# Prompt attention with its two key chunks laid into one row of 128: 64x64 score tiles, half the transposes

## The chip, the cores and the metric

The program runs on all 8 cores of one Trainium2 chip, the same code on each, with no traffic between cores. The metric is the device time in microseconds of the slowest core. TensorE does the matrix products and the transposes into PSUM, VectorE and ScalarE read PSUM, GpSimd does a few small sums, and SyncE (SP) issues nearly all DMAs.

## The reference, cut to what matters

One layer of a decoder: an mLSTM branch and a sliding-window attention branch on the same normalised input, merged by gates, then a squared-ReLU MLP. The prompt has 1024 tokens, and each core owns 128 of them (and 8 new tokens of one sample). The part that the change touches is the attention of the own 128 tokens: 16 heads of 64 channels, 4 key/value heads, each shared by 4 query heads.

```python
def swa_prompt(q, k, v, sinks):        # WINDOW = 128
    ...                                # blocks of 128 queries read their own and the previous block's keys
    diff = qpos[:, :, None] - kpos[:, None, :]
    mask = (diff >= 0) & (diff < WINDOW) & (kpos[:, None, :] >= 0)
    o = sink_attend(qb, band(k), band(v), mask[:, None, None], sinks)

def sink_attend(q, k, v, mask, sinks):
    s = einsum('...kgqd,...ksd->...kgqs', q, k) * (A_HD ** -0.5)
    s = where(mask, s, -inf)
    mx = maximum(max(s, axis=-1), sk)              # sk: a learned logit per head
    p = exp(s - mx[..., None])
    den = sum(p, axis=-1) + exp(sk - mx)
    return einsum('...kgqs,...ksd->...kgqd', p / den[..., None], v)
```

For query t (0 to 127 in its block) the mask leaves keys s > t of the previous block and keys s <= t of the own block: 128 in all, and each position s of a row of 128 belongs to one block or the other.

## The kernel before

Everything is float32. A core first makes the normalised inputs and the keys of all earlier tokens (it has up to 7 blocks of 128 before its own), then multiplies its own tokens by 26 weight blocks of 1024 x 256 (`block_products`, L680), with the prior state (`outer_products`, L721, and `prior_state`, L734), the attention and the mLSTM steps between them, and then runs the output projection and the MLP over the remaining weight blocks.

The order of the work is written out by hand in `make_order`: one list that every engine walks through, each picking its own part of every entry. Small steps are laid between large ones, so that TensorE has a large product to do while other engines read what the small step left in PSUM:

```python
    steps = ["A1 0", "S1", "A2 0", "A1 1", "A3 0", "A2 1", "A1 2", "A3 1", "A2 2", "A1 3", "A3 2", "A2 3", "S2", "A3 3",
             "S3", "N", "M1", "M2"]
    for s in [("b", 9)] + [("U", d) for d in range(KT)]:
        order += [("x", steps.pop(0)), s]
    for h in range(MH):
        order += [("x", steps.pop(0)), ("C", h), ("x", steps.pop(0)), ("b", AT["mv", h])]
```

So TensorE runs A1 0, block 9, S1, U 0, A2 0, U 1, A1 1, U 2, A3 0, U 3, A2 1, U 4, A1 2, U 5, A3 1, U 6, A2 2, U 7, A1 3, C 0, A3 2, a block, A2 3, C 1, S2, a block, A3 3. U is 21 products of 512 columns (L721), C eight products (L734). Attention step n (0 to 3) handles four heads: two query heads of each of two key/value heads, whose channels lie in the lower and the upper 64 partitions.

- A1 (`att_scores`, L813): scores of 128 queries against 256 keys (previous block, then own) into two PSUM banks, `aux[0]` and `aux[1]`, one for each half of the partitions. VectorE (`att_max`, L1507) adds the mask `amask` and takes the row maximum in one instruction for each head, then some small operations (L1515 to L1517); ScalarE (`att_exps`, L1154 and L1156) takes four exponentials with their sums; VectorE (`att_divide`, L1521 to L1523) divides. `DIVIDE` puts the division at the large product that follows the A1.
- A2 (`att_turn`, transposes at L577): eight 128x128 transposes of the probabilities into both banks. ScalarE copies them into `pT` (two copies, recorded at L1046).
- A3 (`att_values`, L830): values times `pT`, four products, into `aux[0]`; ScalarE copies the result into `bT`.

A semaphore, `aux_read`, counts the steps whose PSUM banks have been read. TensorE waits for it at the beginning of every small step (`aux_step`): the banks of the step before must be free. Before A2 n TensorE waits for `at_prob` (the division). Besides, VectorE's part of the steps A2 0 to A3 1 begins with a slice subtraction for a later U (`slice_lo`, L1325), which waits for ScalarE's `slice_hi`, which waits for an earlier U to be finished. Loads of weight blocks are issued by SP in a fixed order, each when the slot it goes to has been used up (L554).

Of the kernel before, what the change touches and what calls it, by code (L numbers as in the profile page):

```python
# [23 lines left out]
ALU = mybir.AluOpType  # L24
# [4 lines left out]
P = 128  # L29
# [3 lines left out]
TP = SEQ // CORES  # L33
TS = 8
# [4 lines left out]
MH, DK, DV = 4, 128, 256  # L39
VA = DV + 1  # L40
NKV, GRP, HD = 4, 4, 64
HPAIR = NKV // 2
WIN = 128
FF = 4096
EPS = 1e-6
BIG = 1e30
# [39 lines left out]


_W = [("g_in", KT), ("g_mlp", KT), ("g_fin", KT), ("mnorm", KT), ("ident", P), ("ltri", P), ("utri", P), ("cmask", P),
      ("amask", 2 * P), ("wmask", TS), ("smask", WIN + TS), ("negid", MH), ("sel", 2 * MH), ("bias", 2 * MH), ("sink_b", 16),
      ("sink_s", 1), ("valid", NPRI * MH), ("vneg", NPRI * MH), ("sm_b", MH), ("sm_c", 1)]  # L90
CST, NCST = {}, 0
for _name, _n in _W:
# [113 lines left out]
def build_program(nc):  # L206
# [26 lines left out]
    with es:  # L233
# [5 lines left out]
        sb = alloc_in(es)  # L239
# [7 lines left out]
        aux = [es.enter_context(nc.psum_tensor(f"aux{n}", [P, 512], F32)) for n in range(2)]  # L247
# [3 lines left out]
        def c(name, rows=P):  # L251
            at, n = CST[name]
            return cst[0:rows, at:at + n]
# [7 lines left out]
        akT = sb("akT", [P, HPAIR, 2 * P + TS])  # L261
# [8 lines left out]
        wg_raw = sb("wg_raw", [P, KT, COLT])  # L270
        with ExitStack() as s:
            junk = alloc_in(s)("junk", [P, D])
        prob = sb("prob", [P, GRP, 2 * P])
        with ExitStack() as s:
            pT = alloc_in(s)("pT", [P, 2, GRP * P])
        rows = sb("rows", [P, (NPRI + 2) * P])
# [3 lines left out]
        y_smp = sb("y_smp_sb", [P, YS_C])  # L280
        nt_row = sb("nt_row", [P, TO])
        neghalf = sb("neghalf", [P, 2 * MH])
        w_exp = sb("w_exp", [P, MH, P])
        w_exp_s = sb("w_exp_s", [P, TS])
        wgt_s = sb("wgt_s", [P, TW])
        k_s = sb("k_s", [P, MH, TW])
# [29 lines left out]
        st = sb("st", [P, 8, MH])  # L316
# [7 lines left out]
        aqT = sb("aqT", [P, KT, TO])  # L324
# [102 lines left out]
        aux_made, aux_read = sem("aux_made"), sem("aux_read")  # L427
# [58 lines left out]
        def bc_t(v, n):  # L486

            return v.unsqueeze(2).broadcast_to([v.shape[0], v.shape[1], n])
# [84 lines left out]
        def _(pe):  # L573
            mm = nc.tensor.matmul

            def tr(out, in_, rows):
                return nc.tensor.transpose(out, in_, c("ident", rows)[:, 0:rows])  # L577
# [228 lines left out]
            def att_scores(n):  # L806
                p, g0 = n // 2, 2 * (n % 2)
                if n == 0:
                    pe.wait_ge(act_out, AT["aq", 3] + 1)
                for g in range(2):  # L810
                    for half in range(2):
                        at = slice(HD * half, HD * half + HD)
                        last = mm(aux[half][:, g * 2 * P:(g + 1) * 2 * P], aqT[at, p * GRP + g0 + g, 0:TP],  # L813
                                  akT[at, p, 0:2 * P], start=True, stop=True)
                return last

            def att_turn(n):
                pe.wait_ge(at_prob, n + 1)
                for kb in range(2):
                    for x in range(GRP):  # L820
                        last = tr(aux[kb][:, x * P:(x + 1) * P], prob[:, x, kb * P:(kb + 1) * P], P)
                return last

            def att_values(n):
# [211 lines left out]
        def _(act):  # L1036
# [8 lines left out]
            def copy(out, in_, **kw):  # L1045
                return nc.scalar.activation(out, in_, ACT.Copy, **kw)  # L1046
# [21 lines left out]
            def made(name):  # L1068
                act.wait_ge(made_of(name), AUX_AT[name] + 1)
# [90 lines left out]
            def aux_step(name):  # L1160
                key, *arg = name.split()
                n = int(arg[0]) if arg else 0
                if key == "G1":
                    gate_logs()
                elif key == "G4":
                    gate_exps()
                elif key == "PK":
                    made(name)
                    copy(akT[:, :, 0:P], aux[0][:, 0:HPAIR * P].rearrange("p (a t) -> p a t", a=HPAIR))\
                        .then_inc(aux_read, 1)  # L1170
                elif key == "AN":
                    made(name)
                    copy(vk_own[:, :], aux[0][:, :])
                    copy(vk_smp[:, :], aux[1][0:TS, :]).then_inc(aux_read, 1)
                elif key == "N":
                    made(name)
                    copy(Cst[:, :, DV:VA], aux[0][:, 0:MH].unsqueeze(2)).then_inc(aux_read, 1)
                elif key == "A1":
                    att_exps(n)
                elif key == "A2":  # L1180
                    made(name)
                    for kb in range(2):
                        ins = copy(pT[:, kb, :], aux[kb][:, :])
                    ins.then_inc(aux_read, 1)
                elif key == "A3":
                    made(name)
                    j = (n // 2) * GRP + 2 * (n % 2)
                    copy(bT[:, j:j + 2, 0:TP], aux[0][:, 0:2 * P].rearrange("p (g t) -> p g t", g=2)).then_inc(aux_read, 1)
                elif key == "S1":
                    act.wait_ge(ss_max, 1)  # L1190
                    nc.scalar.activation(sst[:, 3:4], sst[:, 3:4], ACT.Exp)
                    nc.scalar.activation(sp[:, :], sp[:, :], ACT.Exp, bias=sst[:, 2:3], scale=ATT_SCALE,
                                         accum_out=sst[:, 4:5]).then_inc(ss_exp, 1)
                elif key == "S2":
                    made(name)
                    copy(spT[:, :], aux[0][:, 0:P])
                    copy(spTn[:, :], aux[1][0:TS, 0:P]).then_inc(aux_read, 1)
                elif key == "S3":
                    made(name)
                    copy(bT[:, :, TP:TO], aux[0][:, 0:KT * TS].rearrange("p (j t) -> p j t", j=KT)).then_inc(aux_read, 1)  # L1200
                elif key == "V0":
                    made(name)
                    for x in range(2):
                        ins = copy(vn[:, 2 * x:2 * x + 2, 0:DV], aux[x][:, :].rearrange("t (h c) -> t h c", h=2))
                    ins.then_inc(aux_read, 1)
                elif key == "V1":
                    made(name)
                    copy(vs[:, 0:DV], pri[0][:, 0:DV]).then_inc(smp_read, 1)
# [82 lines left out]
        def _(dve):  # L1291
# [36 lines left out]
            def made(name):  # L1328
                dve.wait_ge(made_of(name), AUX_AT[name] + 1)
# [168 lines left out]
            def sinks_of(n):  # L1498
                p, g0 = n // 2, 2 * (n % 2)
                return c("sink_b").rearrange("t (v g) -> t v g", g=GRP)[:, 2 * p:2 * p + 2, g0:g0 + 2]  # L1500

            def att_max(n):
                made(f"A1 {n}")
                for half in range(2):
                    for g in range(2):
                        x = 2 * half + g
                        ins = nc.vector.tensor_tensor_reduce(  # L1507
                            out=prob[:, x, :], in0=aux[half][:, g * 2 * P:(g + 1) * 2 * P], in1=c("amask"), scale=1.0,
                            scalar=-BIG, op0=ALU.add, op1=ALU.max, accum_out=st[:, 0, x:x + 1])
                ins.then_inc(aux_read, 1)  # L1510
                dve.wait_ge(aux_read, AUX_AT[f"A1 {n}"] + 1)

                def two(x):
                    return st[:, x, :].rearrange("t (v g) -> t v g", g=2)
                link(stt(two(1), two(0), ATT_SCALE, sinks_of(n), ALU.mult, ALU.max))  # L1515
                nc.vector.tensor_scalar(st[:, 2, :], st[:, 1, :], -1.0, None, ALU.mult)
                tt(two(3), sinks_of(n), two(1), ALU.subtract).then_inc(at_max, 1)  # L1517

            def att_divide(n):
                dve.wait_ge(at_exp, n + 1)  # L1520
                link(tt(st[:, 5, :], st[:, 4, :], st[:, 3, :], ALU.add))  # L1521
                link(nc.vector.reciprocal(st[:, 5, :], st[:, 5, :]))
                tt(prob[:, :, :], prob[:, :, :], bc_t(st[:, 5, :], 2 * P), ALU.mult).then_inc(at_prob, 1)  # L1523

            def smp_softmax():
                made("S1")
# [59 lines left out]
            def aux_step(name):  # L1586
# [9 lines left out]
                    gate_spread()  # L1596
                elif key == "A1":
                    att_max(n)
                elif key == "S1":
                    smp_softmax()  # L1600
                elif key == "M1":
# [29 lines left out]
                elif key == "Q7":  # L1631
# [6 lines left out]
                    dve.wait_ge(smp_read, AUX_AT["Q7"] + 1)  # L1638
                    stt(hT[:, :, :], sig[:, 0, :, :], 1.0, hT[:, :, :], ALU.add, ALU.mult).then_inc(h_gated, 1)

            dve.wait_ge(first_in, 16)
            dve.wait_ge(half_x_in, 16)
            gain(0, LOW_K, half_x_gain)
# [177 lines left out]
def constants(core, norm_attn, norm_mlp, norm_final, mlstm_norm, b_gate, sinks, state_m):  # L1821
# [3 lines left out]
    def put(name, v):  # L1825
        at, n = CST[name]
        out[:, at:at + n] = v
# [3 lines left out]
    put("ltri", s > t)  # L1831
    put("utri", s <= t)
    put("cmask", np.where(t >= s, BIG, -BIG))
    put("amask", np.concatenate([np.where((t > s) & (core > 0), 0.0, -BIG), np.where(t <= s, 0.0, -BIG)], axis=1))
    w, new, q = np.arange(WIN)[None, :], np.arange(TS)[None, :], s % TS
    put("smask", np.concatenate([np.where(w > q, 0.0, -BIG), np.where(new <= q, 0.0, -BIG)], axis=1))
    put("wmask", np.where((s % TW < TS) & (np.arange(TS)[None, :] >= s % TW), BIG, -BIG))
# [62 lines left out]
```

## Time and profile before

| | us |
|---|---|
| median of three runs | 396.23 |
| lowest of the three | 396.16 |
| profiled execution, its own time | 397.53 |
| span of its slowest core (core 2) | 395.7 |
| spans of the eight cores | 393.5 to 395.7 |
| TensorE busy in the span | 379.0 |
| VectorE, ScalarE, GpSimd busy | 116.9, 91.7, 17.7 |

The profile is of one execution, read on the slowest core. PE is TensorE's products, PEld its weight loads, DVE is VectorE, ACT ScalarE, SPq the queue of SyncE. A busy time is the time in which an engine had an instruction running; records of TensorE overlap, so a record's own length is longer than the time from one to the next. The chain of waits is followed back from the last instruction to what released it. Times within the run are from the start of the span.

### The profile page before, as it was taken

Reading aid. Unit: us, or ns where it says so; the run is one execution under the profiler, and the core shown is the slowest. Engines: PE = TensorE matmul, PEld = TensorE weight load, DVE = VectorE, ACT = ScalarE, POOL = GpSimd, SP = SyncE. Lnnn points to the kernel's source line nnn. Section 1 sums busy time; section 2 is a strip of 40 time slices with the busy share of each in tenths; the row PEclk is TensorE's granted clock in tenths of the full one; section 3 lists DMA queues with packets and bytes.
Section 4 is the critical chain, followed back from the end, with each engine's and each line's share of the span. In section 5 each row is a group of like instructions: output and inputs, shape, how many; then the busy total and the mean of one; then the engine's idle time right before and its main releaser. Section 6 shows DMA issues by size and latency. Waiting matters only on the chain.

```text
span 395.7 us, 6647 instructions; the slowest of 8 cores (393.5 to 395.7 us)
## 1 busy us (share of the span) xinstructions
PE 379.0 (96%) x2912; PEld 346.2 (87%) x2912; DVE 116.9 (30%) x284; ACT 91.7 (23%) x206; POOL 17.7 (4%) x33
## 2 busy tenths in 40 slices
PE   1899989999999999999999999999999999999995
PEld 1677769899987777798998899999999999999994
DVE  0564330158943332300103342212621220000102
ACT  1453383125534534321121200122000000101101
POOL 1000001006500000000000100000000000000000
PEclk9999999999999999999999999999999999999999
DMA  7999058337880000592597467999989898891001
GB/s 154 322 275 341 28 214 287 141 108 219 250 277 0 2 0 0 150 330 108 185 322 238 147 207 248 313 335 340 332 294 279 282 302 270 265 305 48 2 2 66
DMA packets 14417, 79.03 MB, mean 200 GB/s; under 512 B 2692, under 2 KB 3092, under 8 KB 6324
## 3 DMA queue, kind: packets, MB, share of 16 engines
q1 hardware_dynamic: 14244, 78.34, 61.0%
q8 instruction: 23, 0.38, 0.4%
q10 hardware_dynamic: 144, 0.26, 0.2%
q14 instruction: 6, 0.05, 0.0%
HBM read 76.61 MB, written 2.23 MB: 199 GB/s over the span
## 4 chain that ended last, share of the span: by engine, by line
PE 90%; DMA 5%; SPq 2%; DVE 1%; issue 1%; DVEq 0%; ACT 0%
PE pair L680 55%; PE pri L721 10%; DMA xt_raw<-x_prior_t 5%; PE pair L694 4%; PE pri L734 4%; PE pri L613 3%; PE aux L577 2%; PE pri L705 2%; PE pri L602 1%; PE aux L813 1%; PE aux L830 1%; PE pair L613 1%; SPq L509 1%; SPq L512 1%; PE aux L741 0%
## 5 line engine op out<-in xcount | busy, mean ns | idle before, releaser
L680 PE MATMUL pair<-xn,slot_a 128*128 128x136 f32 x736 | 89.3, 281 | 0.0
L680 PEld LDWEIGHTS pair<-xn,slot_a 128*128 128x128 f32 x736 | 86.5, 190 | 2.0 <-issue 1.9
L589 PE MATMUL pri<-wk_raw,xt_raw 128*128 128x256 f32 x64 | 16.3, 416 | 9.7 <-DMA wk_raw<-blocks 9.2
L589 PEld LDWEIGHTS pri<-wk_raw,xt_raw 128*128 128x128 f32 x64 | 13.0, 207 | 12.7 <-issue 8.6
L680 PE MATMUL pair<-xn,slot_d 128*128 128x136 f32 x192 | 23.1, 280 | 0.0
L1123 ACT ACTIVATE sq<-x 128x272 f32<-128x272 f32 x3 | 1.3, 430 | 94.0 <-DVE x L1378 94.0
L680 PEld LDWEIGHTS pair<-xn,slot_d 128*128 128x128 f32 x192 | 22.5, 190 | 0.2 <-issue 0.2
L721 PE MATMUL pri<-kw_hi,xd_hi 128*128 128x512 f32 x56 | 22.7, 405 | 0.0
L721 PE MATMUL pri<-kw_lo,xd_hi 128*128 128x512 f32 x56 | 21.9, 391 | 0.0
L721 PE MATMUL pri<-kw_hi,xd_lo 128*128 128x512 f32 x56 | 21.8, 390 | 0.0
L680 PE MATMUL pair<-xn,slot_e 128*128 128x136 f32 x160 | 19.3, 280 | 0.0
L680 PEld LDWEIGHTS pair<-xn,slot_e 128*128 128x128 f32 x160 | 18.8, 190 | 0.3 <-issue 0.3
L1373 DVE SCALAR_TENSOR_TENSOR hx<-pair,ms_row 128x272 f32<-128x272 f32 x14 | 6.2, 442 | 35.4 <-PE pair L680 35.3
L1102 ACT ACTIVATE sig<-pair 128x272 f32<-128x272 f32 x12 | 4.8, 398 | 48.4 <-PE pair L680 48.4
L680 PE MATMUL pair<-xn,slot_c 128*128 128x136 f32 x128 | 15.5, 279 | 0.0
L680 PE MATMUL pair<-hid,slot_a 128*128 128x136 f32 x128 | 15.2, 279 | 0.0
L680 PEld LDWEIGHTS pair<-xn,slot_c 128*128 128x128 f32 x128 | 15.1, 190 | 0.0
L680 PEld LDWEIGHTS pair<-hid,slot_a 128*128 128x128 f32 x128 | 15.0, 190 | 0.0
L734 PE MATMUL pri<-slot_a,ut 128*128 128x256 f32 x64 | 14.8, 384 | 0.0
L734 PEld LDWEIGHTS pri<-slot_a,ut 128*128 128x128 f32 x64 | 11.8, 190 | 2.2 <-issue 0.7
L1378 DVE TENSOR_TENSOR x<-pair,x 128x272 f32<-128x272 f32 x3 | 1.3, 442 | 41.7 <-PE pair L680 41.7
L721 PEld LDWEIGHTS pri<-kw_hi,xd_hi 128*128 128x128 f32 x56 | 10.5, 188 | 3.5 <-issue 1.4
(352 smaller groups left out, 554.2 us busy)
## 6 DMA issues: line engine op xcount, KB each, us to landing
slot_a<-blocks SPq DMA_DIRECT2D x33, 1024.0 KB, 6.6
slot_d<-blocks SPq DMA_DIRECT2D x10, 1024.0 KB, 8.0
slot_e<-blocks SPq DMA_DIRECT2D x8, 1024.0 KB, 7.3
slot_c<-blocks SPq DMA_DIRECT2D x5, 1024.0 KB, 7.8
xnat<-x_prior SPq DMA_DIRECT2D x7, 512.0 KB, 13.8
slot_k<-blocks SPq DMA_DIRECT2D x3, 1024.0 KB, 7.0
slot_n<-blocks SPq DMA_DIRECT2D x3, 1024.0 KB, 6.7
xt_raw<-x_prior_t SPq DMA_DIRECT2D x5, 512.0 KB, 14.0
```

The lines of the kernel that those rows point to most:

```text
L509: sp_q.dma_start(dst, xpT_d[j][:, ks, :]).then_inc(count or xp_in[j], 16)
L512: sp_q.dma_start(wk_raw[:, n, at], blocks_d[n][:, at]).then_inc(count, 16)
L577: return nc.tensor.transpose(out, in_, c("ident", rows)[:, 0:rows])
L589: last = mm(pri[j % 2][:, blk * WC:(blk + 1) * WC], xt_raw[:, j, k, :], wk_raw[:, blk, k * WC:(k + 1) * WC], start=(k == 0), stop=(k == KT ...
L613: last = mm(out, x[:, j, k, :], wk_hi[:, :, k * WC:(k + 1) * WC], start=False, stop=(x is xt_lo and k == KT - 1))
L680: last = mm(pair[e % 2][:, u, 0:TO], w[:, at:at + P], x[:, k0 + k, :], start=(first and k == 0), stop=(final and k == KT - 1))
L694: last = mm(pair[e % 2][:, u, 0:TO], weights(b)[:, at:at + P], hid[:, i, :], start=(i == 0), stop=(i == FF // P - 1))
L705: last = mm(pri[n][:, 0:WC], x6[:, k, :], weights(b)[:, k * WC:(k + 1) * WC], start=(k == 0), stop=(k == KT - 1))
L721: last = mm(pri[d % 2][:, :], x[:, j, :], w[:, j, :], start=(j == 0 and m == 0), stop=(j == NPRI - 1 and m == 2))
L734: last = mm(pri[h % 2][:, 0:DV], ut[:, k, h * DK:(h + 1) * DK], weights(b)[:, k * WC:(k + 1) * WC], start=(k == 0), stop=(k == KT - 1))
L1102: nc.scalar.activation(sig[:, n, us, :], out, ACT.Tanh, scale=0.5).then_inc(act_out, 1)
L1373: stt(hx[:, :, :], out, 0.0, by_row(ms_row), ALU.max, ALU.mult).then_inc(dve_out, 1)
```

## The change

The scores are now made in 64x64 tiles of the array: for each head and each half of the queries, the 192 keys that this half can see (queries 0 to 63: keys 0 to 191 of the 256; queries 64 to 127: keys 64 to 255). On VectorE two copies take the own block's scores out of PSUM into `prob`, now 128 wide, and two predicated copies lay the previous block's scores over them wherever s > t (mask `older`). Maxima (with a mask that is zero but on core 0), exponentials and division then work on 128 instead of 256 positions, A2 turns four matrices instead of eight, into one bank, and VectorE, instead of ScalarE, empties it: two products with the masks `ltri` and `utri` part the turned row again into `pT` of the previous and of the own block. A3 is as it was. A memset of the last quarter of `aux[1]` is put at VectorE's start. `prob` and `w_exp` share the place that `prob` had.

```diff
-      ("amask", 2 * P), ("wmask", TS), ("smask", WIN + TS), ...
+      ("older", P), ("nobody", P), ("wmask", TS), ("smask", WIN + TS), ...
...
-        prob = sb("prob", [P, GRP, 2 * P])
+        prob = sb("prob", [P, GRP, P])
+        w_exp = sb("w_exp", [P, MH, P])
...
                 for g in range(2):
                     for half in range(2):
                         at = slice(HD * half, HD * half + HD)
-                        last = mm(aux[half][:, g * 2 * P:(g + 1) * 2 * P], aqT[at, p * GRP + g0 + g, 0:TP],
-                                  akT[at, p, 0:2 * P], start=True, stop=True)
+                        for q in (0, QH):
+                            last = mm(aux[half][q:q + QH, g * 2 * P + q:g * 2 * P + q + QH + P],
+                                      aqT[at, p * GRP + g0 + g, q:q + QH], akT[at, p, q:q + QH + P], start=True, stop=True)
...
             def att_turn(n):
                 pe.wait_ge(at_prob, n + 1)
-                for kb in range(2):
-                    for x in range(GRP):
-                        last = tr(aux[kb][:, x * P:(x + 1) * P], prob[:, x, kb * P:(kb + 1) * P], P)
+                for x in range(GRP):
+                    last = tr(aux[0][:, x * P:(x + 1) * P], prob[:, x, :], P)
...
-                elif key == "A2":                      # on ScalarE
-                    made(name)
-                    for kb in range(2):
-                        ins = copy(pT[:, kb, :], aux[kb][:, :])
-                    ins.then_inc(aux_read, 1)
...
             def att_max(n):
                 made(f"A1 {n}")
+                both = [(prob[:, 2 * half:2 * half + 2, :], aux[half][:, :].rearrange("t (g b s) -> t g b s", g=2, b=2))
+                        for half in range(2)]
                 for half in range(2):
-                    for g in range(2):
-                        x = 2 * half + g
-                        ins = nc.vector.tensor_tensor_reduce(
-                            out=prob[:, x, :], in0=aux[half][:, g * 2 * P:(g + 1) * 2 * P], in1=c("amask"), scale=1.0,
-                            scalar=-BIG, op0=ALU.add, op1=ALU.max, accum_out=st[:, 0, x:x + 1])
+                    out, scores = both[half]
+                    ins = nc.vector.tensor_copy(out, scores[:, :, 1, :])
+                link(ins)
+                for half in range(2):
+                    out, scores = both[half]
+                    ins = nc.vector.copy_predicated(out, older.broadcast_to([P, 2, P]), scores[:, :, 0, :])
                 ins.then_inc(aux_read, 1)
                 dve.wait_ge(aux_read, AUX_AT[f"A1 {n}"] + 1)
+                for x in range(GRP):
+                    ins = nc.vector.tensor_tensor_reduce(
+                        out=prob[:, x, :], in0=prob[:, x, :], in1=c("nobody"), scale=1.0, scalar=-BIG, op0=ALU.add,
+                        op1=ALU.max, accum_out=st[:, 0, x:x + 1])
+                link(ins)
...
-                tt(prob[:, :, :], prob[:, :, :], bc_t(st[:, 5, :], 2 * P), ALU.mult).then_inc(at_prob, 1)
+                tt(prob[:, :, :], prob[:, :, :], bc_t(st[:, 5, :], P), ALU.mult).then_inc(at_prob, 1)
...
+                elif key == "A2":                      # on VectorE
+                    made(name)
+                    for kb, keep in enumerate((c("ltri"), c("utri"))):
+                        ins = tt(by_head(pT[:, kb, :]), by_head(aux[0][:, :]),
+                                 keep.unsqueeze(1).broadcast_to([P, GRP, P]), ALU.mult)
+                    ins.then_inc(aux_read, 1)
...
+            nc.vector.memset(aux[1][:, 3 * P:], 0.0)
```

`link` gives an instruction a semaphore and makes VectorE wait for it before the next one.

## Rows read from the trace of the kernel before

**Rows 1.** The page: busy shares; slices of TensorE's granted clock.

```profile
PE 379.0 (96%) x2912; PEld 346.2 (87%) x2912; DVE 116.9 (30%) x284; ACT 91.7 (23%) x206; POOL 17.7 (4%) x33
...
PEclk9999999999999999999999999999999999999999
```

**Rows 2.** TensorE's waits, whole run (total us, times, longest), first and last.

```profile
PE pri L589 <- DMA wk_raw<-blocks: 9.2, 2, 8.7
...
PE pri L589 <- DVE xt_raw L1303: 0.5, 1, 0.5
```

**Rows 3.** Busy us of PE, PEld, DVE, ACT, POOL; clock; DMA share; GB/s.

```profile
108.00:186.00 78.00, 78.00 (x461) 63.44 (x460) 22.17 (x72) 28.22 (x77) 0.33 (x3) 1.00 0.33 113
```

**Rows 4.** Waits of the loads' queue: total us, times, longest.

```profile
SPq L554 <- PE pair L680: 216.5, 51, 12.8
```

**Rows 5.** Chain of waits by time (start us, us, what), 100 to 190.

```profile
108.81 1.06 PE aux L813 x8
...
119.19 0.87 PE aux L577 x8
...
124.85 1.06 PE aux L813 x8
...
130.90 1.02 PE aux L830 x8
...
165.09 1.02 PE aux L830 x8
...
170.01 0.87 PE aux L577 x8
```

**Rows 6.** Timeline of L813 and L841: start us, us, records merged.

```profile
124.78 0.19 PEld L813 LDWEIGHTS aux<-akT,aqT 64*128 64x128 f32 x2 [0.35 <-issue]
124.78 0.49 PE L813 MATMUL aux<-akT,aqT 64*128 64x256 f32 x2
...
124.78 0.30 PEld L813 LDWEIGHTS aux<-akT,aqT 64*128 64x128 f32 x4 [0.35 <-issue]
...
125.10 0.81 PE L813 MATMUL aux<-akT,aqT 64*128 64x256 f32 x6
...
125.32 0.60 PE L813 MATMUL aux<-akT,aqT 64*128 64x256 f32 x4
...
113.71 0.33 PE L841 MATMUL aux<-ckT,qsm 64*32 64x128 f32 x4
```

**Rows 7.** Groups by shape, VectorE, then ScalarE: busy us, mean ns.

```profile
L1507 DVE CUSTOM_DVE_ANT_0 prob<-aux,cst_sb 128x256 f32<-128x256 f32 x16 | 5.8, 420 | 10.3 <-PE aux L813 10.3
L1523 DVE TENSOR_TENSOR prob<-prob,st 128x1024 f32<-128x1024 f32 x4 | 4.9, 1224 | 0.1
...
L1334 DVE RECIPROCAL rt_row<-rt_row 128x136 f32<-128x136 f32 x2 | 2.0, 1004 | 10.4 <-ACT rt_row L1246 10.0 <-ACT rt_row L1280 0.4
...
L1613 DVE TENSOR_TENSOR kwo<-aux,ex 128x512 f32<-128x512 f32 x1 | 0.7, 692 | 2.8 <-PE aux L577 2.8
...
L1527 DVE CUSTOM_DVE_ANT_0 sp<-aux,cst_sb 128x136 f32<-128x136 f32 x1 | 0.3, 291 | 0.0
...
L1156 ACT ACTIVATE prob<-prob,st 128x256 f32<-128x256 f32 x16 | 7.9, 493 | 0.0
...
L1046 ACT ACTIVATE pT<-aux 128x512 f32<-128x512 f32 x8 | 4.3, 594 | 0.6 <-PE aux L577 0.6
...
L1192 ACT ACTIVATE sp<-sp,sst 128x136 f32<-128x136 f32 x1 | 0.4, 394 | 0.0
```

**Rows 8.** Timeline of VectorE: start us, us, idle before.

```profile
120.79 1.09 DVE L1325 TENSOR_TENSOR xd_lo<-xnat,xd_hi 128x896 fp32r<-128x896 f32 x1 [3.05 <-ACT xd_hi L1046]
...
127.46 0.42 DVE L1507 CUSTOM_DVE_ANT_0 prob<-aux,cst_sb 128x256 f32<-128x256 f32 x1
...
161.49 0.42 DVE L1507 CUSTOM_DVE_ANT_0 prob<-aux,cst_sb 128x256 f32<-128x256 f32 x1 [9.47 <-PE aux L813]
...
166.06 1.22 DVE L1523 TENSOR_TENSOR prob<-prob,st 128x1024 f32<-128x1024 f32 x1
```

More of the change, by code:

```diff
@@ L43 @@
 WIN = 128
+QH = P // 2
 FF = 4096
@@ L88 @@
 _W = [("g_in", KT), ("g_mlp", KT), ("g_fin", KT), ("mnorm", KT), ("ident", P), ("ltri", P), ("utri", P), ("cmask", P),
-      ("amask", 2 * P), ("wmask", TS), ("smask", WIN + TS), ("negid", MH), ("sel", 2 * MH), ("bias", 2 * MH), ("sink_b", 16),
+      ("older", P), ("nobody", P), ("wmask", TS), ("smask", WIN + TS), ("negid", MH), ("sel", 2 * MH), ("bias", 2 * MH), ("sink_b", 16),
       ("sink_s", 1), ("valid", NPRI * MH), ("vneg", NPRI * MH), ("sm_b", MH), ("sm_c", 1)]
@@ L282, in build_program @@
         neghalf = sb("neghalf", [P, 2 * MH])
-        w_exp = sb("w_exp", [P, MH, P])
         w_exp_s = sb("w_exp_s", [P, TS])
@@ L1500, in sinks_of @@
                 return c("sink_b").rearrange("t (v g) -> t v g", g=GRP)[:, 2 * p:2 * p + 2, g0:g0 + 2]
+            older = c("older").bitcast(mybir.dt.int32).unsqueeze(1)
             def att_max(n):
                 made(f"A1 {n}")
+                both = [(prob[:, 2 * half:2 * half + 2, :], aux[half][:, :].rearrange("t (g b s) -> t g b s", g=2, b=2))
+                        for half in range(2)]
                 for half in range(2):
-                    for g in range(2):
-                        x = 2 * half + g
-                        ins = nc.vector.tensor_tensor_reduce(
-                            out=prob[:, x, :], in0=aux[half][:, g * 2 * P:(g + 1) * 2 * P], in1=c("amask"), scale=1.0,
-                            scalar=-BIG, op0=ALU.add, op1=ALU.max, accum_out=st[:, 0, x:x + 1])
+                    out, scores = both[half]
[4 more added lines that the diff above has]
+                    ins = nc.vector.copy_predicated(out, older.broadcast_to([P, 2, P]), scores[:, :, 0, :])
                 ins.then_inc(aux_read, 1)
                 dve.wait_ge(aux_read, AUX_AT[f"A1 {n}"] + 1)
+                for x in range(GRP):
[3 more added lines that the diff above has]
+                link(ins)
                 def two(x):
@@ L1833, in constants @@
     put("cmask", np.where(t >= s, BIG, -BIG))
-    put("amask", np.concatenate([np.where((t > s) & (core > 0), 0.0, -BIG), np.where(t <= s, 0.0, -BIG)], axis=1))
+    put("older", t > s)
+    put("nobody", np.where((t > s) & (core == 0), -BIG, 0.0))
     w, new, q = np.arange(WIN)[None, :], np.arange(TS)[None, :], s % TS
```

## The prediction

> **What bounds the kernel now.** I read the busy shares first, then TensorE's waits, then the chain of waits in order of time, and only then single stretches. TensorE is busy for 379.0 of 395.7 us, at the granted clock of 2.4 GHz, nine tenths or more of full speed in every slice [rows 1]; no other engine passes 30%. Its waits over the whole run are four, from 9.2 us for the first key weights, the only one for a transfer, down to 0.5 us [rows 2]. Between 108 and 186 us, where the changed attention runs, it is busy 78.00 of 78.00 us [rows 3]. The queue that loads the weights waits 216.5 us in total for TensorE to free a slot [rows 4], while TensorE waits for no weights after the start. So in this stage and behind it a microsecond taken from TensorE's stream comes off the end, and one added to another engine costs nothing until TensorE stands waiting for its result.
>
> The chain of that stage [rows 5] is TensorE alone, and each attention step has a length there: the scores (L813) 1.06 us, the turns (L577) 0.87 us, the values (L830) 1.02 us. Each comes four times, and the four of a kind differ by nothing in the second decimal.
>
> **What the change removes on TensorE.** The turns: eight transposes take 0.87 us, 0.109 each, so four fewer give back 0.435 us, four times: **1.74 us**. They are the same instructions on the same shapes, so this term is firm; I bound it by 1.6 and 1.75.
>
> The scores: four products of 64 x 128 weights and 256 columns become eight of 64 x 64 and 192 columns. The trace shows two records for each product. The score rows [rows 6] show records in pairs: two weight loads and two products stand at 124.78, and the next pairs of products begin at 125.10 and 125.32; the two halves of the heads run beside each other, in the upper and lower 64 rows of the array. Four rounds of two take 1.06 us; a round of 256 columns is 0.22 us (from 125.10 to 125.32), so 0.88 us are rounds and 0.18 us are paid once for going in and out. After the change there are 16 records. If all four quadrants run together, there are again four rounds, of 192 columns, 0.165 us each: 0.66 + 0.18 = 0.84 us, a gain of 0.22 us. If only two run together, there are eight rounds: 1.32 + 0.18 = 1.50 us, a loss of 0.44 us. The nearest row is that of the sample scores, L841: four products of 64 x 32 tiles start within one stretch of 0.05 us, and all four are done 0.33 us after the first began; two of them share a row half with different data streaming through it [rows 6]. That is the property in question, so I take four together: 4 x 0.22 = **0.88 us** (bounds: +1.0 with faster loads of 64 weight columns, -1.76 with two together).
>
> Here the Trainium skill speaks against the change: "TensorE: Matmul & The Clock Gate", Part 3 (Packing small matmuls), says that weight loads overlap running products only where their row groups differ, and two of the new tiles share each row half. By that rule the sum would be the one of the third rival. The score rows speak otherwise already: four weight loads are over at 125.08 while the first two products, in the same two row halves, run to 125.27 [rows 6].
>
> **What it moves and adds elsewhere.** All of this lies beside TensorE unless a deadline is missed.
>
> *Reading the scores (VectorE).* Today four masked maxima read the two banks, 0.42 us each [rows 7], and free them. After, two copies and two predicated copies of 128 x 256 come first. I price a copy at 0.42, as the reading of the same 256 scores. A predicated copy stands nowhere in the trace: from below 0.42, the same elements read from PSUM; from above the slowest operation there per element, the reciprocal of 136 elements in 1.00 us, so 1.9 us for 256. It is an element-wise pass with three operands like the masked maxima, so I take 0.42 and keep 1.9 for the range. The wait between copies and predicated copies is about 0.1. The banks are then free 4 x 0.42 + 0.1 = 1.8 us after the start instead of 1.5. What waits for that is the next auxiliary step on TensorE. In A1 1, VectorE begins at 127.46, behind the slice subtraction [rows 8], and is done at 129.3; the values step stands at 130.90 on the chain, less the 0.22 of the shorter scores: 1.4 us to spare, and the same in A1 2. In A1 3 it begins at 161.49 and is done at 163.3, against 165.09 [rows 5, 8]: 1.8 us to spare, and A1 0, which also has products of another kind between it and the next step, gets the same.
>
> *Maxima, exponentials, division.* Four maxima over 128 elements now follow, at the 0.29 us of the sample maximum with 136 [rows 7], overlapped to about 0.22: +0.9 with a wait of 0.1. The four exponentials get 128 elements instead of 256: the sample's 136 took 0.39 against 0.49, so -0.4 together. The division shrinks from 1024 elements (1.22 us) to 512 (0.69): -0.5. With +0.3 from the reading the probabilities come about 0.4 us later than now. The tightest turn is A2 3: its division starts at 166.06, ends at 167.28, and the turns stand at 170.01 [rows 5, 8]. About 2.3 us remain.
>
> *Emptying the turned banks moves from ScalarE to VectorE.* Two ScalarE copies of 0.59 us per step leave [rows 7]; nothing waited for ScalarE there, so this gains nothing. VectorE gets two products with a mask, 128 x 512 from PSUM, at 0.69 each. The new wait on VectorE is for the turns. Queued behind it in A2 0 are the next slice subtraction and the next score reading, and neither can start before TensorE's outer products that follow the turns have ended. Ahead of it stands the slice subtraction that ends at 120.79 + 1.09 = 121.88 [rows 8]; with 1.4 us behind it the banks are free at 123.3. TensorE wants them for A1 1, at 124.85 less 0.44: 1.1 us to spare, the same in A2 1; in A2 2 and A2 3 VectorE is idle. Cover enough, and if it were gone each missed microsecond would cost its whole length.
>
> *The rest.* One memset of 128 columns ahead of VectorE's wait for the first inputs: hidden by the 9.2 us wait for the key weights [rows 2]. The masks take as many columns as the one they replace. No load is added; those that wait for a freed slot start earlier with TensorE.
>
> **Sum.** 1.74 + 0.88 = 2.6 us. The profiled execution took 397.53 us (span 395.7 and 1.8 around it) and would take 394.9. The median of the runs, 396.23, lies 1.3 lower; the same difference puts it at **393.6 us**.
>
> **Rivals.**
> 1. *Two tiles together, not four.* For it: the scores now run in pairs. Against it: L841's four. The scores then lose 4 x 0.44 = 1.76, and the turns' 1.74 are eaten: 396.2 us, no change.
> 2. *Slower: VectorE's predicated copies hold the score banks.* Their place is every A1; TensorE waits at S1, A3 0, A3 1 and A3 2. With the spare times above (1.8, 1.4, 1.4, 1.8) it decides from a predicated copy of about 1.1 us, and the gain of 2.6 is gone at 1.55 us (two copies late by 2.25: stalls of 0.45 + 0.85 + 0.85 + 0.45). At the upper bound, 1.9 us, late by 3.0: 1.2 + 1.6 + 1.6 + 1.2 = 5.6, so 396.2 - 2.6 + 5.6 = 399.2 us. Against it: the passes over 512 and 1024 elements cost no more per element than the masked maxima, only the reciprocal lies out [rows 7].
> 3. *Loads of the same row half don't overlap its products.* Each of the four rounds would pay a weight load; the loads of two score tiles take 0.19 us [rows 6]. 4 x (0.165 + 0.19) + 0.18 = 1.6 us against 1.06, four times a loss of 0.54, so 396.2 - 1.74 + 2.16 = 396.6 us. Against it: the overlap that the score rows show. This is what the page named above would make of it.
> 4. *The gain doesn't reach the end*, because weights or the first loads set it. Against: no wait of TensorE for weights [rows 2, 4]. 396 us.
>
> **How the numbers follow.** The forecast gets 0.80, the first rival 0.08, the second 0.06, the third 0.03, the fourth 0.03. The predicted time is the forecast's, 393.6. Its own range, with a gain of 2.3 to 2.8 (turns 1.6 to 1.75, scores 0.7 to 1.0) and an estimate of 0.9 us either way for repeats (the two lowest runs are 0.07 apart, the profiled one 1.3 above the median), is 392.5 to 394.8. To hold eight in ten it must also take in part of the cases at 396: 392.4 to 396.3. Two per cent, about what a measurement of this kernel can tell from no change, is 7.9 us. Neither the whole of the turns and scores (4 x (1.06 + 0.87) = 7.7 us) nor the second rival's upper bound reaches that: faster 0.01, within 0.97, slower 0.02.
>
> **What would show it.** Right: in the chain of waits four score entries of about 0.84 us and four turn entries of about 0.44; score records starting in fours; no wait of TensorE between 108 and 186 us; two ScalarE reads fewer and two VectorE products of about 0.69 us more per step, over before the next scores. Wrong: score entries of 1.5 us or more (rivals 1 and 3: records in pairs for the first, gaps with loads in them for the third); predicated copies above 1.1 us with TensorE waiting ahead of S1 or the values (rival 2); shorter entries with an unchanged end (rival 4).

## The result and the profile after

The changed kernel takes **393.91 us** (median of four runs, 393.73 to 394.18) against 396.23 us for the kernel before (median of three, 396.16 to 396.56): a ratio of 0.994, with a 95% interval of 0.992 to 0.9959. It is faster by 2.3 us, clear of the noise and far inside two per cent; the forecast was 393.6 us and a gain of 2.6. The profiled execution took 393.94 us, with a span of 392.1 us on core 1.

A fourth run of the kernel before took 468.02 us and is left out, and in the runs of the experiments many cores had a lower mean granted clock than the others (mostly 0.92), so that below only cores at 0.99 or more are compared.

The chain of waits in order of time (start us, us, what), kernel after, from the first scores to the prior norms (L804), the first step that belongs to neither attention nor its neighbours; lines moved by one or two:

```profile
108.05 0.81 PE aux L815 x16
...
118.18 0.44 PE aux L578 x4
118.61 4.79 PE pri L722 x21
123.40 0.81 PE aux L815 x16
124.21 4.98 PE pri L722 x21
129.19 1.02 PE aux L831 x8
...
157.53 0.81 PE aux L815 x16
158.34 0.06 issue
158.40 3.69 PE pri L735 x16
162.09 1.02 PE aux L831 x8
...
167.02 0.44 PE aux L578 x4
...
185.25 0.79 PE aux L804 x8
```

The same view of the kernel before had 1.06 and 0.87 us where 0.81 and 0.44 (once 0.43) now stand [rows 5], and the values are unchanged at 1.02. There is one entry that was not there: 0.06 us of "issue" behind the last scores, with the state products (L735, before L734) after it at 3.69 us instead of 3.65. To measure the stage I take the time from the first score entry to the prior norms. In the chain it is 185.25 - 108.05 = 77.20 us. Before, the two ends of it, and the last scores with the state products behind them, are

```profile
108.81 1.06 PE aux L813 x8
...
160.37 1.06 PE aux L813 x8
161.44 3.65 PE pri L734 x16
...
188.68 0.79 PE aux L803 x8
```

or 79.87 us. The stage gave back **2.67 us**, and the median of the runs 2.3. This length is a sharp measure: read from the first records of the two steps it is 79.77 to 79.79 us on all eight cores before and 77.10 to 77.12 after, while the spans of the cores scatter by 1.5 us and more. That scatter lies ahead of the stage: the first scores begin at 106.65 to 108.75 us before and at 106.17 to 107.98 after. From there to the end of the program's last product it is 282.37 to 282.39 us on the eight cores before and 279.70 to 279.72 after, so the 2.67 us reach the end whole.

Inside a score entry, kernel after: the timeline of one stretch (start us, us, records merged), products first, loads behind.

```profile
123.01 0.39 PE L722 MATMUL pri<-kw_hi,xd_lo 128*128 128x512 f32 x1
123.33 0.39 PE L815 MATMUL aux<-akT,aqT 64*64 64x192 f32 x4
...
123.33 0.21 PEld L815 LDWEIGHTS aux<-akT,aqT 64*64 64x64 f32 x8 [0.35 <-issue]
...
123.33 0.56 PE L815 MATMUL aux<-akT,aqT 64*64 64x192 f32 x8
```

Four products start together at 123.33 and run 0.39 us; all eight loads of the first two rounds are over at 123.54, while those four still run in the same row halves. The first eight products are over at 123.89, so a round adds 0.17 us. That is four quadrants at once, and loads beside products of their own row half. The ends of products are modelled in this profile, but the length of the entry says the same: it is 0.81 us, where the third rival's sum, with a load paid in every round, has 1.6. The sentence of the Trainium skill that the prediction weighed ("TensorE: Matmul & The Clock Gate", Part 3: weight loads overlap running products only where the row groups differ) does not hold for these tiles.

VectorE's new groups in the stage, kernel after (busy us, mean ns | idle before):

```profile
L1608 DVE TENSOR_TENSOR pT<-aux,cst_sb 128x512 f32<-128x512 f32 x8 | 5.1, 684 | 5.6 <-PE aux L578 5.6
L1514 DVE CUSTOM_DVE_ANT_0 prob<-prob,cst_sb 128x128 f32<-128x128 f32 x16 | 3.7, 287 | 0.1
...
L1510 DVE COPY_PREDICATED prob<-cst_sb,aux 128x256 f32<-128x256 int32 x8 | 3.1, 440 | 0.1
L1506 DVE COPY prob<-aux 128x256 f32<-128x256 f32 x8 | 3.0, 417 | 4.9 <-PE aux L815 4.9
...
L1529 DVE TENSOR_TENSOR prob<-prob,st 128x512 f32<-128x512 f32 x4 | 2.8, 692 | 0.1
```

The predicated copy, which had no row before, costs 0.44 us, next to the 0.42 that was taken and far from the bound of 1.9. TensorE has no wait in the stage that ends on VectorE; its waits over the whole run are two of the old ones, at the start:

```profile
PE pri L590 <- DMA wk_raw<-blocks: 9.6, 1, 9.6
PE pair L642 <- issue: 1.7, 1, 1.7
```

### The profile page after: what moved, and what is told of

Same layout as the page of the kernel before. It is cut to its first block, busy times and chain, and to the rows that moved or that the text cites. A ratio compares the mean times of both kernels' runs of the same rounds, so it can differ in the third digit from the quotient of the medians.

```text
span 392.1 us, 6696 instructions; the slowest of 8 cores (390.6 to 392.1 us)
## 1 busy us (share of the span) xinstructions
PE 376.3 (96%) x2928; PEld 344.7 (88%) x2928; DVE 124.2 (32%) x309; ACT 85.6 (22%) x198; POOL 17.7 (5%) x33
## 4 chain that ended last, share of the span: by engine, by line
PE 96%; DMA 2%; issue 1%; DVE 0%; SPq 0%; DVEq 0%; ACT 0%
PE pair L681 56%; PE pri L722 10%; PE pri L590 4%; PE pair L695 4%; PE pri L614 4%; PE pri L735 4%; DMA wk_raw<-blocks 2%; PE pri L603 2%; PE pri L706 2%; PE aux L578 1%; PE aux L831 1%; PE pair L614 1%; PE aux L633 1%; PE aux L815 1%; PE aux L742 0%
## 5 line engine op out<-in xcount | busy, mean ns | idle before, releaser
L590 PEld LDWEIGHTS pri<-wk_raw,xt_raw 128*128 128x128 f32 x64 | 13.9, 219 | 12.0 <-issue 9.6
L735 PE MATMUL pri<-slot_a,ut 128*128 128x256 f32 x64 | 14.7, 383 | 0.1
L735 PEld LDWEIGHTS pri<-slot_a,ut 128*128 128x128 f32 x64 | 11.8, 190 | 2.2 <-issue 0.8
```

What stands on the lines that cost most here:

```text
L590: last = mm(pri[j % 2][:, blk * WC:(blk + 1) * WC], xt_raw[:, j, k, :], wk_raw[:, blk, k * WC:(k + 1) * WC], start=(k == 0), stop=(k == KT ...
L735: last = mm(pri[h % 2][:, 0:DV], ut[:, k, h * DK:(h + 1) * DK], weights(b)[:, k * WC:(k + 1) * WC], start=(k == 0), stop=(k == KT - 1))
```

## The experiments

The theory: the turns and the scores each shorten TensorE's stream by themselves, their gains add up and reach the end, and VectorE's additional work is hidden by 1.25 us or more of spare time at each place, as read from the trace of the changed kernel. The rivals: only one of the two pays; the tiles work only in the order in which they were written; VectorE is already at the edge. Each run is read by its stage as above (chain times of one core).

| kernel | scores, turns (us) | stage (us) | to before | to changed |
|---|---|---|---|---|
| before | 1.06, 0.87 | 79.87 | | +2.67 |
| changed | 0.81, 0.44 | 77.20 | -2.67 | |
| turns only | 1.06, 0.44 | 78.12 | -1.75 | +0.92 |
| scores only | 0.81, 0.87 | 78.95 | -0.92 | +1.75 |
| query half outermost | 0.82, 0.44 | 77.24 | -2.63 | +0.04 |
| tiles of 32 | 0.70, 0.44 | 76.87 | -3.00 | -0.33 |
| predicated copies twice | 0.81, 0.44 | 77.20 | -2.67 | 0.00 |
| predicated copies five times | 0.85, 0.44 | 82.93 | +3.06 | +5.73 |
| masks three times | 0.81 to 0.88, 0.44 | 80.86 | +0.99 | +3.66 |
| tiles of 32, late wait | 0.70, 0.44 | 76.67 | -3.20 | -0.53 |
| changed, again | 0.81, 0.44 | 77.19 | -2.68 | -0.01 |

In the row of the five-fold copies 0.85 is the length of the two score entries that the chain shows, A1 0 and A1 3; there it leaves TensorE for VectorE at their end.

Whole runs came out above their expected times: 394.80 and 395.98 us for the copies made twice and 394.90 for the changed kernel again (393.9 expected), 399.74 for the masks three times (397.2), 396.14 for the scores alone (395.4). The kernel before, beside the copies and the masks, was up as well, at 396.88 to 400.17 us. So the verdicts go by the stage.

**The turns alone, and the scores alone.** The first puts the old scores into the changed kernel:

```diff
-                        for q in (0, QH):
-                            last = mm(aux[half][q:q + QH, ...], aqT[at, ..., q:q + QH], akT[at, p, q:q + QH + P], ...)
+                        last = mm(aux[half][:, g * 2 * P:(g + 1) * 2 * P], aqT[at, p * GRP + g0 + g, 0:TP],
+                                  akT[at, p, 0:2 * P], start=True, stop=True)
```

> The changed kernel with the scores put back: four products of 64x128 tiles and 256 keys per step, everything else as changed. Theory (both parts lie on TensorE's chain and add): score entries 1.06 us, turn entries 0.44 us, so the time is 396.4 - 4 x 0.43 = 394.7 us (394.9 from the changed kernel's 393.9 + 4 x 0.25). Rival (only the tiles give the gain, the turns were hidden): 396.4. Rival (the turns give it all): 393.9.

The second makes the same edit the other way round in the kernel before, with the memset of `aux[1]`. It was run twice, and its entries are read from the second run.

> The kernel before with the scores alone changed to 64x64 tiles with 192 keys (the masked maxima then read some columns that no product wrote; the mask drops them). Theory: score entries 0.81 us, turn entries 0.87 us as before, 396.4 - 4 x 0.25 = 395.4 us. Rival (the tiles gain nothing by themselves): 396.4.

> The kernel before with the scores alone in 64x64 tiles, again, to read its entries at the full granted clock: 0.81 us for the scores, 0.87 us for the turns, 396.4 - 1.0 = 395.4 us. Rival (the tiles gain nothing by themselves): 396.4.

The chain of the turns alone (core 7), and under it that of the scores alone (second run, core 2):

```profile
108.11 1.06 PE aux L814 x8
...
118.50 0.44 PE aux L578 x4
...
186.23 0.79 PE aux L804 x8
```

```profile
108.87 0.81 PE aux L815 x16
...
118.99 0.87 PE aux L578 x8
...
160.48 0.06 issue
160.54 3.69 PE pri L735 x16
...
187.82 0.79 PE aux L804 x8
```

Turns -1.75, scores -0.92, together -2.67: the two add up to the whole, and neither was hidden. In whole spans the same order shows less sharply: the mean of the cores was 392.4 us for the turns alone against 394.3 for the kernel before beside it, and 393.0 and 393.2 for the two runs of the scores alone against 394.3 and 394.2. The scores' four entries gained 4 x 0.25 = 1.0, but the stage 0.08 less, and the 0.06 us of "issue" with the longer state products (3.69 for 3.65) stand here too, without the other half of the change.

**The query half outermost.** In the changed kernel four neighbours in program order are four quadrants. Here two are:

```diff
-                for g in range(2):
-                    for half in range(2):
-                        ...
-                        for q in (0, QH):
+                for q in (0, QH):
+                    for g in range(2):
+                        for half in range(2):
```

> The changed kernel with the loops of the scores turned: the query half is outermost, so that four products for queries 0 to 63 come first, and two neighbours use two quadrants instead of four neighbours four. If products start in program order, two run together: eight rounds of 0.163 us, 1.5 us for each score entry, 393.9 + 4 x 0.69 = 396.7 us, the first rival's time. If TensorE picks among the waiting products whatever quadrant is free: 0.81 us and 393.9.

The entries are 0.82 us. A short stretch of the timeline of TensorE, core 0:

```profile
123.62 0.41 PE L815 MATMUL aux<-akT,aqT 64*64 64x192 f32 x4
```

Still four start together, within 0.04 us. A record does not name its quadrant; that the third and fourth are the fifth and sixth products of the program is read from the length of the entry. Started in program order, the eight products would need six rounds of 0.163 us at the least, an estimated 1.1 us with the 0.16 once, and not 0.82. TensorE takes a later product when its quadrant is free. The first rival was thus further off than I had it: the pairs of the old scores were not a matter of order but of there being only two tiles in the array.

**Tiles of 32.** The same step once more:

```diff
-QH = P // 2
+QH = P // 4
...
-                        for q in (0, QH):
+                        for q in range(0, P, QH):
```

> The changed kernel with query tiles of 32 instead of 64, each against the 160 keys that it can see: sixteen products per step in eight tiles of 64x32. If eight run together: four rounds of 160 columns, 0.136 us each, and 0.16 us once: 0.70 us for a score entry instead of 0.81, 393.9 - 4 x 0.11 = 393.5 us. Rival (weight loads set the pace, at 0.02 to 0.03 us for one of 32 columns as the sample scores show, so 0.16 to 0.26 for a round of eight): 0.80 to 1.2 us, 393.9 to 395.5.

The entries are 0.70 us as expected, so eight tiles run together and loads do not set the pace. But the stage gained 0.33 us and not 0.44. The chain of core 0 around the last scores says why:

```profile
154.95 0.02 issue
154.97 0.70 ACT ut L1047
155.67 0.14 issue
155.80 3.69 PE pri L735 x16
```

Here the last scores have left the chain. Behind the last outer products ScalarE reads their bank into `ut` for 0.70 us, and the first state product (L735) waits for that slice. The scores of A1 3 lie between the two and were this wait's cover: 1.06 us hid it, 0.81 us just does not (the 0.06 us of "issue"), and 0.70 us leaves 0.17 open. In the changed kernel itself the reading is

```profile
157.57 0.69 ACT L1047 ACTIVATE ut<-pri,cst_sb 128x512 f32<-128x512 f32 x1 [4.54 <-PE pri L722]
```

It ends at 158.26, and the first state product starts 0.14 us later, at 158.40: the same 0.14 us as in the chain above.

**Predicated copies twice and five times.** They write the same values again:

```diff
+                for again in range(2):          # 5 in the other
+                    if again:
+                        link(ins)
                     for half in range(2):
                         out, scores = both[half]
                         ins = nc.vector.copy_predicated(out, older.broadcast_to([P, 2, P]), scores[:, :, 0, :])
```

> The changed kernel with each pair of predicated copies done twice (the second writes the same values). The score banks come free 0.8 us later. By the spare times read from the changed trace (2.2 us in A1 0, 1.55 in A1 1 and A1 2, 1.85 in A1 3) nothing waits: 393.9 us. Rival (VectorE is already on the path): up to 4 x 0.8 more, 397.1.

> The changed kernel with each pair of predicated copies done five times, so that the score banks come free 3.2 us later, as if one copy took 2 us. The second rival's mechanism: TensorE waits ahead of S1, A3 0, A3 1 and A3 2 for 3.2 less the spare time, 1.0 + 1.65 + 1.65 + 1.35 = 5.6 us, so 399.5 us. If the spare times are larger than read: less. If nothing on TensorE waits for these banks: 393.9.

Twice: the stage is 77.20 us to the hundredth. Five times: 5.73 us more, and the runs took 400.18 to 402.61 us, 1.0082 times the kernel before (1.0047 to 1.0118). TensorE's waits in the five-fold kernel (total us, times, longest):

```profile
PE aux L831 <- DVE prob L1513: 4.5, 3, 1.7
...
PE aux L842 <- DVE prob L1513: 1.0, 1, 1.0
```

Three waits ahead of the values and one ahead of the sample scores, 5.5 us, where 1.65 + 1.65 + 1.35 and 1.0 were expected. So the second rival's mechanism is real, at the places it named; it lacked only a slow copy. At its tightest places (A1 1 and A1 2) the kernel has about 0.7 us more of cover than the twice-done copies used: 1.55 us of spare time less 0.8.

**Masks three times.** The same for the emptying of the turned banks on VectorE:

```diff
+                    for again in range(3):
+                        if again:
+                            link(ins)
                         for kb, keep in enumerate((c("ltri"), c("utri"))):
                             ins = tt(by_head(pT[:, kb, :]), by_head(aux[0][:, :]), ...)
```

> The changed kernel with the two masked products that empty the turned banks done three times, 2.6 us more of VectorE in each A2. By the spare times read from the changed trace (1.25 us in A2 0 and A2 1, 3.4 in A2 2, about 2.0 in A2 3) TensorE waits 1.35 us ahead of A1 1 and of A1 2, nothing ahead of A1 3 and 0.6 us ahead of S2: 393.9 + 3.3 = 397.2 us. Rival (these banks are not waited for): 393.9.

```profile
PE aux L815 <- DVE pT L1611: 2.7, 2, 1.4
...
PE aux L578 <- DVE pT L1611: 0.6, 1, 0.6
```

The waits are 3.3 us as expected, ahead of A1 1, A1 2 and S2. The stage grew by 3.66: 0.14 of the rest are the two score entries behind a wait, 0.88 us instead of 0.81, and 0.22 are the two turns of S2, which are entered behind a wait too. The chain of the changed kernel, and under it that of the three-fold masks (core 2), have

```profile
170.91 0.22 PE aux L578 x2
```

```profile
173.09 0.04 issue
173.13 0.44 PE aux L578 x2
```

**Tiles of 32 with a late wait.** If the last slice's reading is the wait, the first state product can begin without it, since only its last eighth reads that slice:

```diff
                 if h == 0:
-                    pe.wait_ge(u_read, KT)
+                    pe.wait_ge(u_read, KT - 1)
...
                 for k in range(KT):
+                    if h == 0 and k == KT - 1:
+                        pe.wait_ge(u_read, KT)
```

> Query tiles of 32 with 160 keys (as in the run with tiles of 32), and the first state product waits for the last slice that ScalarE writes only ahead of its last eighth, where it is read, instead of at its start. Theory: the score entries are 0.70 us, and the 0.17 us for which TensorE waited for that slice behind the shorter scores (and the 0.06 us in the changed kernel) are gone: 4 x 0.11 + 0.06 = 0.5 us under the changed kernel, 393.4 us. Rival (the wait only moves to the last eighth): 393.7.

> The changed kernel as it is, on the same chip as the two beside it, as their base line: score entries 0.81 us, 393.9 us, and 2.5 us under the kernel before.

The chain of core 5:

```profile
157.27 0.70 PE aux L817 x32
157.98 3.65 PE pri L737 x16
161.63 1.02 PE aux L833 x8
```

The last scores are back on the chain, no "issue" behind them, and the state products are at 3.65 us again. The stage is 76.67 us, 0.52 under the changed kernel on the same chip (77.19) and 3.20 under the kernel before. In whole spans, the mean of the cores was 391.0 us (12 cores) against 391.7 for the changed kernel (30 cores) and 394.2 for the kernel before (56 cores); of these spans a difference of some tenths is all that can be told, so the stage is what carries the verdict.

## Why the prediction was right, and the step that it missed

- *What bounds the stage.* TensorE alone, and a microsecond off its stream comes off the end. Shown by the two halves: -1.75 and -0.92 add up to -2.67, and by the 2.67 us that stand at the last product.
- *The turns.* 1.74 forecast, 1.73 by the entries (three times 0.43 and once 0.44 less), 1.75 by the stage of the kernel with the turns alone.
- *The scores.* 0.22 each forecast from the pairs' round and a fixed 0.18; 0.25 measured. Four quadrants run together, as the sample scores' row had suggested, and four rounds became 0.21 us shorter (0.163 us each for 0.216, from the starts of their records). The fixed part was not the same: it came down from 0.20 to 0.16 us, with the first loads, of 64 columns instead of 128, at 0.13 us for 0.18. The four entries gained 1.0 us, not 0.88.
- *The step that was missed.* I let no part of the shorter scores be lost, and looked at ScalarE only for the copies that leave it. But the scores of A1 3 were the cover of ScalarE's last reading of `ut`, and 0.06 us of it came out, with 0.04 more in the state products. The prediction looked for whoever waits for the work that is added, and not for what the removed time had been hiding. It is a tenth of a microsecond here, and 0.17 us of wait with tiles of 32. That the sum, 2.62 us, came within 0.05 of the stage's 2.67 is in part luck: the 0.12 us that the scores gave beyond the forecast paid for this 0.10.
- *VectorE's reading.* Banks free 1.8 us after the start, forecast; 1.6 measured: two copies take 0.75 us and two predicated ones 0.78, as neighbours overlap. The price of a single one was right, the sum without overlap 0.2 too high. Where 1.4 us to spare were forecast ahead of the values (A1 1 and A1 2), 1.55 were there, and the five-fold copies waited about as that says.
- *Probabilities 0.4 us later.* From the start of the reading to the end of the division it was 0.1 us more (5.9 against 5.8). From the start of the scores it is 0.1 us less in A1 0 and A1 3, and 0.1 us more in A1 1 and A1 2, where VectorE begins behind the slice subtraction.
- *The masks on VectorE.* 0.69 us each forecast, 0.68 measured, 1.1 us to spare forecast, 1.25 read, and the three-fold masks waited as that says.
- *The rivals.* Two at a time: refuted by records in fours, in either order. Slow predicated copies: refuted by 0.44 us, and the mechanism confirmed where they are made slow. Loads that don't overlap: refuted by eight loads over while four products run, in an entry of 0.81 us. A gain that stays behind: refuted, 2.67 us in the stage and at the last product, 2.3 in the runs.

## What to carry to other kernels

Cut a step that stands alone on the bounding engine, price it by the engine's own rounds (records that start together count once, plus a fixed way in and out), and price what is added elsewhere by the time to the next reader; doubling and multiplying that work is a cheap way to see how far the edge is. And ask of every stretch that gets shorter what it had been covering: the reading of the step before it may be the next wait. When a gain is smaller than the scatter of the whole run, measure the stage from one entry of the chain to another.

## What the runs showed of the hardware that I had not expected

- TensorE does not keep program order among tiles: with neighbours in two quadrants only, four products still started within 0.04 us, and the score entry was 0.82 us against 0.81.
- Eight 64x32 tiles run together as well: 32 records in 0.70 us.
- A predicated copy of 128x256 float32 out of PSUM costs what a plain copy does, 0.44 against 0.42 us.
- A small step that TensorE entered behind a wait was longer than the same one run into: 0.88 against 0.81 us for the scores, 1.09 against 1.02 for the values. For the two turns of S2 it was 0.22 us: 0.44 against 0.22.
